# A hybrid decoder layer on eight cores: first x slice in two halves, and the sum of later keys carried as one row

**Profiler page.** How to read it: one execution, slowest core, us unless ns; L and a number is a source line. 1 busy time by engine, 2 the same in 40 slices (tenths; PEclk the granted TensorE clock), 3 DMA queues, 4 the chain that set the end, 5 groups by cost and what they waited for, 6 DMA issues and landing times.

```text
span 394.6 us, 6926 instructions; the slowest of 8 cores (391.8 to 394.6 us)
## 1 busy us (share of the span) xinstructions
PE 382.2 (97%) x2918; PEld 351.6 (89%) x2918; DVE 191.6 (49%) x418; ACT 114.5 (29%) x212; POOL 71.6 (18%) x113
## 2 busy tenths in 40 slices
PE   4999999999999999999999999999999999999993
PEld 4788878888699998999999999999999999999993
DVE  1895169920107557766666524312665555540003
ACT  3842120110204225253534260014532333240000
POOL 3230043000062211418643100013000000000000
PEclk9699999999999999999999999999999999999998
DMA  7999610191091408998893187985688886668701
GB/s 157 278 275 301 179 56 27 51 326 50 3 328 43 192 2 266 311 160 180 230 354 141 76 256 267 312 299 202 239 301 314 266 306 221 238 207 298 292 2 54
DMA packets 11614, 79.50 MB, mean 201 GB/s; under 512 B 2576, under 2 KB 3728, under 8 KB 7104
## 3 DMA queue, kind: packets, MB, share of 16 engines
q1 hardware_dynamic: 7632, 74.99, 59.2%
q10 hardware_dynamic: 3296, 2.31, 2.5%
q0 software_dynamic: 656, 1.76, 1.2%
HBM read 77.82 MB, written 1.24 MB: 200 GB/s over the span
## 4 chain that ended last, share of the span: by engine, by line
PE 95%; DMA 2%; DVE 1%; ACT 1%; issue 0%; POOL 0%; SPq 0%; DVEq 0%
PE ps L932 25%; PE ps L1137 20%; PE ps L872 12%; PE ps L916 11%; PE ps L1153 10%; PE ps L1119 4%; PE ps L1003 3%; PE ps L1028 2%; DMA ring<-w_in 2%; PE ps L1013 2%; PE ps L1018 2%; DVE sub L792 1%; PE ps L929 0%; PE ps L903 0%; PE ps L923 0%; PE ps L1068 0%
## 5 line engine op out<-in xcount | busy, mean ns | idle before, releaser
L1137 PE MATMUL ps<-h,ring 128*128 128x131 f32 x704 | 80.2, 275 | 0.3 <-ACT h L562 0.3
L1137 PEld LDWEIGHTS ps<-h,ring 128*128 128x128 f32 x704 | 79.8, 190 | 0.7 <-issue 0.5
L932 PE MATMUL ps<-h,ring 128*128 128x131 f32 (+2 forms) x640 | 79.8, 280 | 0.0
L932 PEld LDWEIGHTS ps<-h,ring 128*128 128x128 f32 x640 | 74.7, 189 | 4.7 <-issue 3.3
L1153 PE MATMUL ps<-g_t,ring 128*128 128x129 f32 x352 | 39.5, 274 | 0.0
L1153 PEld LDWEIGHTS ps<-g_t,ring 128*128 128x128 f32 x352 | 39.4, 191 | 0.0
L833 DVE SCALAR_TENSOR_TENSOR conv<-up_x,conv_p,conv 128x131 f32<-128x131 f32 x88 | 27.4, 353 | 14.0 <-ACT conv L574 13.2
L574 ACT ACTIVATE conv<-up_x,conv_p 128x131 f32<-128x131 f32 x44 | 19.6, 492 | 47.8 <-DVE up_x L823 47.8
L417 POOL TENSOR_SCALAR soft_hi<-soft 128x520 fp32r<-128x520 f32 x16 | 17.1, 1069 | 68.6 <-DVE soft L740 68.6
L517 ACT ACTIVATE soft<-zb 128x520 f32<-128x520 f32 x16 | 10.2, 639 | 61.6 <-DVE zb L703 61.6
L916 PE MATMUL ps<-w_lo,x_hi 128*128 128x512 f32 x64 | 25.3, 396 | 0.0
(11 more groups left out here) (176 smaller groups left out, 545.8 us busy)
## 6 DMA issues: line engine op xcount, KB each, us to landing
ring<-w_in SPq DMA_DIRECT2D x11, 2048.0 KB, 17.2
ring<-w_up SPq DMA_DIRECT2D x11, 2048.0 KB, 9.7
ring<-w_dn SPq DMA_DIRECT2D x8, 1408.0 KB, 6.9
ring<-w_br SPq DMA_DIRECT2D x3, 2048.0 KB, 9.8
x_raw<-x_keys SPq DMA_DIRECT2D x8, 513.0 KB, 9.5
ring<-w_out SPq DMA_DIRECT2D x2, 2048.0 KB, 10.5
ring<-w_in SPq DMA_DIRECT2D x8, 256.0 KB, 10.0
x_str<-x_keys ACTq DMA_DIRECT2D x1, 524.0 KB, 12.7
```

The source lines that it names most:

```text
L932: t = M(out, w[:, k, ct * P:(ct + 1) * P], x[:, k, cols], start=(k == 0), stop=(k == count - 1))
L1137: t = M(tiles(UP_BANKS[n % 4], 2, NQ)[:, i, :], panel(p, KT)[:, k, (2 * (n % 2) + i) * P:(2 * (n % 2) + i + 1) * P], h2[:, k, :], start=(k ...
```

**Old kernel.**

| what | value |
|---|---|
| median of 3 runs | 397.46 us (397.29 to 417.21) |
| profiled execution | 396.31 us, its span 394.6 us |
| busy: PE, PEld, DVE, ACT, POOL | 97%, 89%, 49%, 29%, 18% |
| chain that ended last | PE 95%, DMA 2%, DVE 1%, ACT 1% |
| of it the sums of later keys (L1013), of soft (L1018) | 2%, 2% |
| soft_lo on DVE (L753), 128x520, x16 | mean 1020 ns |
| granted TensorE clock, 5.0 to 9.4, 9.4 to 14, 14 to 18, 18 to 22 us | 1.00, 0.50, 0.72, 1.00 |
| x_raw<-x_keys, x8 | 513 KB each, 9.5 us to landing |
| ring<-w_in by slices, x8 | 256 KB each, 10.0 us to landing |

**Reference program.**

```python
def stick_breaking(q, k, v, bias, qpos):
    kpos = jnp.arange(k.shape[1])
    z = (jnp.einsum('bqhd,bkhd->bhqk', q, k).astype(jnp.float32) * SB_SCALE
         + bias.astype(jnp.float32)[None, :, None, None])
    mask = kpos[None, :] < qpos[:, None]
    log_rest = jnp.where(mask, jax.nn.log_sigmoid(-z), 0.0)
    after = lax.cumsum(log_rest, axis=3, reverse=True) - log_rest
    a = jnp.where(mask, jnp.exp(jax.nn.log_sigmoid(z) + after), 0.0)
    return jnp.einsum('bhqk,bkhd->bqhd', a.astype(v.dtype), v)
```

**Patch.** The first x slice comes in two halves, one on ScalarE's queue and one behind the first weights on SyncE's, which starts with the norm weights. TensorE does the products of the first slice half by half. The tiles later, later_hi, later_lo are gone: after the sums of step i-1 are in PSUM, VectorE takes the row of position 0 of the scores less zb (the whole sum so far), ScalarE writes its rounded part in row 0 of a tile carry and VectorE the rest in row 32; the rows from 64 on hold the bias and from 96 on its rest. One pair of matmuls with a matrix pick, whose rows 0, 32, 64 and 96 are 1, adds all of it.

```diff
+        carry = [sb(f"carry{i}", [P, 2, 2, NA], F32R, s_mix) for i in range(2)]
+        carry_row = sb("carry_row", [1, 2, 2, NA], F32, s_mix)
+        bias_t = sb("bias_t", [P, 2, 2, 2, NA], F32, s_mix)
...
 @block.sync
+            sp.dma_start(gains[:, :, :], norms).then_inc(id_in, 16)
             for k in range(KT):
...
-                sp.dma_start(x_raw[k % len(x_raw)][:, :], x_keys[:, k, :]).then_inc(x_in[k], 16)
+                if k:
+                    sp.dma_start(x_raw[k % len(x_raw)][:, :], x_keys[:, k, :]).then_inc(x_in[k], 16)
                 sp.dma_start(kw[:, k, :], w_in[W_K].rearrange("p (k n) -> p k n", k=KT)[:, k, :]).then_inc(kw_in[k], 16)
+                if k == 0:
+                    sp.dma_start(x_raw[0][:, HALF:TK], x_keys[:, 0, HALF:TK]).then_inc(x_late, 16)
 @block.gpsimd
...
+            G.memset(pick[:, :].bitcast(F32), 0.0).then_inc(pick_zero, 1)
+            pool.wait_ge(pick_zero, 1)
+            for row in CARRY_ROWS:
+                G.memset(pick[row:row + 1, :].bitcast(F32), 1.0).then_inc(pick_made, 1)
...
-                    G.tensor_scalar(later_hi[(i + 1) % 2][:, :, :, :], later[(i + 1) % 2][:, :, :, :], 1.0, 0.0, ALU.mult, ALU.add
-                                    ).then_inc(lhi_made, 1)
 @block.scalar
-            act.dma_start(gains[:, :, :], norms).then_inc(id_in, 16)
+            act.dma_start(x_raw[0][:, 0:HALF], x_keys[:, 0, 0:HALF]).then_inc(x_in[0], 16)
...
+                if k == 0:
+                    A(x_hi[:, 0, 0:HALF], x_raw[0][:, 0:HALF], ACT.Copy, scale=g_pre[:, 0:1]).then_inc(xhi_made, 1)
+                    act.wait_ge(x_late, 16)
+                    A(x_hi[:, 0, HALF:TK], x_raw[0][:, HALF:TK], ACT.Copy, scale=g_pre[:, 0:1]).then_inc(xhi_made, 1)
...
             def head_probs(i):
                 act.wait_ge(cum_ps, i + 1)
+                if (i + 1) % NT:
+                    act.wait_ge(carry_raw, carried(i + 1))
+                    act.wait_ge(rows_zero, 2 * ((i + 1) // NT) + 2)
+                    A(carry[(i + 1) % 2][0:1, :, :, :], carry_row[:, :, :, :], ACT.Copy).then_inc(carry_hi, 1)
                 A(flat(probs[i % 3][:, :, :, :]), scores(i), ACT.Exp).then_inc(a_made, 1)
 @block.vector
...
-                V.tensor_tensor(later_lo[i % 2][:, :, :, :], later0[:, g, :, :, :] if j == 0 else later[i % 2][:, :, :, :],
-                                later_hi[i % 2][:, :, :, :].bitcast(F32), ALU.subtract).then_inc(llo_made, 1)
+                if j:
+                    dve.wait_ge(cum_ps, i)
+                    V.tensor_tensor(flat(carry_row[:, :, :, :]), scores(i - 1)[0:1], flat(zb[(i - 1) % 3][0:1, :, :, :]), ALU.subtract
+                                    ).then_inc(carry_raw, 1)
+                if j < 2:
...
+                    V.memset(carry[i % 2][0:DH, :, :, :].bitcast(F32), 0.0).then_inc(rows_zero, 1)
+                    V.tensor_copy(carry[i % 2][DH:P, :, :, :], bias_t[DH:P, g, :, :, :]).then_inc(bias_hi, 1)
+                    dve.wait_ge(bias_hi, 2 * g + j + 1)
+                    V.tensor_tensor(carry[i % 2][96:P, :, :, :], bias_t[96:P, g, :, :, :], carry[i % 2][96:P, :, :, :].bitcast(F32),
+                                    ALU.subtract).then_inc(bias_lo, 1)
                 s = soft[i % 2][:, :, :, :]
                 dve.wait_ge(ln1_made, i + 1)
                 V.scalar_tensor_tensor(s, zb[i % 3][:, :, :, :], 0.0, s, ALU.max, ALU.add).then_inc(sp_made, 1)
-                if j < NT - 1:
...
-                    V.tensor_tensor(later[(i + 1) % 2][:, :, :, :], before, s, ALU.add).then_inc(later_made, 1)
+                if j:
+                    dve.wait_ge(carry_hi, carried(i))
+                    V.tensor_tensor(carry[i % 2][32:33, :, :, :], carry_row[:, :, :, :], carry[i % 2][0:1, :, :, :].bitcast(F32),
+                                    ALU.subtract).then_inc(carry_lo, 1)
 @block.tensor
+            pe.wait_ge(whi_made, 1)
+            for c in range(2):
+                pe.wait_ge(xhi_made, c + 1)
+                for ct in range(3):
+                    key_products(ct, 0, 0, (c,))
+                pe.wait_ge(xlo_made, c + 1)
+                for ct in range(3):
+                    key_products(ct, 0, 1, (c,))
+                pe.wait_ge(wlo_made, 1)
+                for ct in range(3):
+                    key_products(ct, 0, 2, (c,))
...
             def head_sums(i):
...
-                for part in (later_hi, later_lo):
-                    for hh in range(2):
-                        M(scores(i)[:, hh, :], neg_ones[:, :], flat(part[i % 2][:, :, :, :])[:, hh, :], start=False, stop=False,
-                          skip_group_check=True)
+                if j:
+                    pe.wait_ge(carry_lo, carried(i))
+                for hh in range(2):
+                    M(scores(i)[:, hh, :], pick[:, :], flat(carry[i % 2][:, :, :, :])[:, hh, :], start=False, stop=False,
+                      skip_group_check=True)
```

More of the change, by code:

```diff
@@ L147, in build @@
         neg_tri = sb("neg_tri", [P, P], F32R)
+        pick = sb("pick", [P, P], F32R)
         mask_b = sb("mask_b", [P, 2, 2, NA], BF16)
@@ L255, in build @@
         page_in = [sem(f"page_in{i}") for i in range(2 * NPG)]
-        (params_in, k_first, k_sum_made, sel_made, before_in, before_ps, before_made, vsg_made, pages_in, v_sum_made, k_raw, sq_added, stream_in, id_in, consts, masks, sq_made,
+        (params_in, pick_zero, pick_made, rows_zero, bias_hi, bias_lo, carry_raw, carry_hi, carry_lo, x_late, k_first, k_sum_made, sel_made, before_in, before_ps, before_made, vsg_made, pages_in, v_sum_made, k_raw, sq_added, stream_in, id_in, consts, masks, sq_made,
          ln_made, rs_made, k_left, v_ps, v_left, q_ps, q_made, qcol_made, bias_made, rows_made, z_ps, zb_made, abs_made,
-         exp_made, ln1_made, sp_made, later_made, cum_ps, a_made, av_ps, yc_made, side_ps, side_left, dec_qk, dec_z, dec_abs,
+         exp_made, ln1_made, sp_made, cum_ps, a_made, av_ps, yc_made, side_ps, side_left, dec_qk, dec_z, dec_abs,
          dec_e, dec_l, dec_sp, dec_cum, dec_arg, dec_exp, dec_av, dec_out, sgw_made, pool_step, pool_made, pool_part, gate_dve,
@@ L262, in build @@
          xlo_made, whi_made, wlo_made, sum_made, ss_key, k1_ps, kw_used, rt_part, rt_made, hsum_made, h_ready, state_in,
-         sphi_made, splo_made, lhi_made, llo_made, kv_stored, conv_stored, y_made) = (sem(n) for n in (
-            "params_in", "k_first", "k_sum_made", "sel_made", "before_in", "before_ps", "before_made", "vsg_made", "pages_in", "v_sum_made", "k_raw", "sq_added", "stream_in", "id_in",
+         sphi_made, splo_made, kv_stored, conv_stored, y_made) = (sem(n) for n in (
+            "params_in", "pick_zero", "pick_made", "rows_zero", "bias_hi", "bias_lo", "carry_raw", "carry_hi", "carry_lo", "x_late", "k_first", "k_sum_made", "sel_made", "before_in", "before_ps", "before_made", "vsg_made", "pages_in", "v_sum_made", "k_raw", "sq_added", "stream_in", "id_in",
             "consts", "masks", "sq_made", "ln_made", "rs_made", "k_left", "v_ps", "v_left", "q_ps", "q_made", "qcol_made",
-            "bias_made", "rows_made", "z_ps", "zb_made", "abs_made", "exp_made", "ln1_made", "sp_made", "later_made", "cum_ps",
+            "bias_made", "rows_made", "z_ps", "zb_made", "abs_made", "exp_made", "ln1_made", "sp_made", "cum_ps",
             "a_made", "av_ps", "yc_made", "side_ps", "side_left", "dec_qk", "dec_z", "dec_abs", "dec_e", "dec_l", "dec_sp",
@@ L272, in build @@
             "sum_made", "ss_key", "k1_ps", "kw_used", "rt_part", "rt_made", "hsum_made", "h_ready", "state_in", "sphi_made",
-            "splo_made", "lhi_made", "llo_made", "kv_stored", "conv_stored", "y_made"))
+            "splo_made", "kv_stored", "conv_stored", "y_made"))
         NPARAM = 9
@@ L312, in _ @@
                     sp.wait_ge(sq_made, k - len(x_raw) + 1)
-                    sp.wait_ge(xlo_made, k - len(x_raw) + 1)
-                sp.dma_start(x_raw[k % len(x_raw)][:, :], x_keys[:, k, :]).then_inc(x_in[k], 16)
+                    sp.wait_ge(xlo_made, k - len(x_raw) + 2)
+                if k:
+                    sp.dma_start(x_raw[k % len(x_raw)][:, :], x_keys[:, k, :]).then_inc(x_in[k], 16)
                 sp.dma_start(kw[:, k, :], w_in[W_K].rearrange("p (k n) -> p k n", k=KT)[:, k, :]).then_inc(kw_in[k], 16)
+                if k == 0:
+                    sp.dma_start(x_raw[0][:, HALF:TK], x_keys[:, 0, HALF:TK]).then_inc(x_late, 16)
             for p in (W_VV, W_SG, W_Q, W_U, W_A, *range(W_G, NPANEL)):
@@ L365, in _ @@
                 G.tensor_scalar(w_hi[:, k, :], panel(p, KT)[:, k, :], 1.0, 0.0, ALU.mult, ALU.add).then_inc(whi_made, 1)
+            G.memset(pick[:, :].bitcast(F32), 0.0).then_inc(pick_zero, 1)
+            pool.wait_ge(pick_zero, 1)
+            for row in CARRY_ROWS:
+                G.memset(pick[row:row + 1, :].bitcast(F32), 1.0).then_inc(pick_made, 1)
+                pool.wait_ge(pick_made, CARRY_ROWS.index(row) + 1)
             pool.wait_ge(params_in, 16 * NPARAM)
@@ L407, in _ @@
```

(67 more changed lines are left out.)

**Predicted.** TensorE, busy for 97% of the span, was taken to bound the kernel; 397.46 us less 3.5 us in the attention and 1.6 us at the start gave 392.4 us, range 389.4 to 395.5 us.

**After the run.** Run time went down by 1.3%.

The changed kernel takes 392.17 us (391.80 to 392.87, 6 runs) against 397.40 us: a ratio of 0.9871, with a 95% interval of 0.9858 to 0.9885. It is 5.2 us faster, or 1.3%; 392.4 us was forecast. The ratio leaves out one slow execution of the kernel before (417.21 us).

What follows compares the result with a forecast made beforehand.

Steps and rivals of the forecast that it cites:

- The main cause: Attention, TensorE: each of 16 steps loses one pair of 260-column matmuls, 0.24 us a step, 3.9 us in all.
- The chain of row, copy and Exp: Attention: row read, ScalarE's copy and Exp take 0.70, 0.60 and 0.60 us, leaving about 0.5 us before the next scores.
- The strongest way to slower: Attention: new chain over by 0.75 us in 14 carried steps, costing 10.5 us, giving 402.5 us; slower by over 2%: 0.03.
- The stall of the fill: Attention, steps 1 and 9: VectorE also fills the carry tile; 0.4 us of stall allowed in all.
- The start: First slice: w_hi's weights wait behind less of x; 1.6 us gained, counted out of 2.3 us.
- the lead: After the first slice: the early start should hold, since the second slice's weights are needed only much later; no size.
- The sum: Whole kernel: 397.46 us less 3.5 us (attention) and 1.6 us (start) gives 392.4 us.

**Why the prediction came out right, and which of its terms did not.**

The time came within 0.3 us of the forecast (392.17 against 392.4 us), but so close a hit was in part luck: two terms were off, in opposite directions.

**The main cause.** TensorE is busy through the whole attention, so each of the 16 steps gets shorter by the pair of matmuls that it loses, 0.24 us. This was forecast as 3.9 us, and it is the larger part of what was gained: with a second pair put back on a matrix of zeros, and all the rest of the change kept, the stage from the first scores to the w_out product grew by 3.64 us, from 129.85 to 133.49 us, and the kernel took 395.82 us, a ratio of 0.9979 to the kernel before against 0.9871 for the change. The work taken off GpSimd (71.6 to 58.9 us busy) brings nothing by itself: with the pair put back GpSimd was still free of it (61.2 us busy) and the gain was lost. VectorE had no less to do (191.6 us busy before, 195.9 us after).

**The chain of row, copy and Exp.** The prediction reckoned 0.70, 0.60 and 0.60 us and some 0.5 us of room before the next scores. Measured: 0.68, 0.63 and 0.58 us, and 0.6 us of room in the shortest steps. So outside the steps that fill the carry tile it costs nothing. With 1.1 us more on it (the row copied three times, the fill moved out of the way) six steps stalled, 0.5 us in five of them and 0.2 us in one, and the stage grew by 2.8 us. The strongest way to slower named in the prediction was a chain that runs over by 0.75 us in all 14 carried steps. It did not come about, and this run suggests that it charged too many steps: a chain 0.5 us too long for the six short steps left the others all but untouched.

**The stall of the fill: the step that failed.** The prediction allowed 0.4 us for filling the carry tile on VectorE in steps 1 and 9. It was 1.2 us, all of it in steps 9 and 10. The mechanism was the right one: with the fill moved to steps 2 and 3 the stage fell by 1.2 us to 128.67 us. The size was off, because the length of the fill was not set against the room. The three operations of the fill take 1.7 us, and they delay the whole chain that follows them: soft and soft_lo, then zb of the next step, which stands behind soft_lo on VectorE, then that step's Ln, then the row copy and the Exp, which stand behind the Ln on ScalarE. The Exp has 0.6 us of room, so about 1.1 us are left, and 1.2 us were lost; the 0.5 us of room in the prediction would have given the same. TensorE waits twice on the way, for soft_lo and for the Exp, but it is one delay: steps 9 and 10 together take 13.10 us on every core, however much of it falls in step 9. Steps 0 and 1 have long units of other work and hide their fill.

**The start.** Forecast 1.6 us, a figure chosen between nothing and 2.3 us; measured 1.9 us up to the first scores on the slowest core and 1.7 us on the mean. The start alone took 394.48 against 396.54 us. One profiled execution of each kernel leaves some tenths open: in the five kernels with the new start the slowest core reached its first scores at 115.36 to 116.02 us, in the three without it at 117.39 to 118.16 us. The cause given, that the first weights no longer wait behind the whole of x, is only part of it. With the weights ahead of a whole x slice w_hi is just as early, but TensorE then waits for x_hi, the first product comes at 10.2 us and all of the gain is gone: 394.25 us, against 393.50 us for the kernel with only the carried row. The early weights bring nothing without the early half of x; the early half without the early weights was not run. The prediction also said that the lead holds because the second slice's weights are needed much later. On the slowest core they are. On an early core of the kernel with only the start changed, which began at 6.84 us and ran the first slice at 2.4 GHz, they were not there, TensorE idled 2.48 us, and the clock was 1.2 GHz when it went on. The metric is the slowest core's, so this cost nothing here.

**The sum.** Attention 2.5 us instead of 3.5, start 1.9 instead of 1.6: 4.4 us, where the span fell by 4.5 us. The medians differ by 0.7 us more than that. The profiled execution of the kernel before took 396.31 us, 1.1 us less than its median, and that of the kernel after 391.84 us, 0.3 us less. Eleven executions of the kernel before on another chip spread from 395.14 to 397.91 us, so 0.7 us is within what single executions differ by; it helped the forecast to come so close.

**What to carry to other kernels.**

Where one engine is busy without a gap, price a change by that engine's start-to-start times, and then look for the shortest stretch in which the new chain must fit; here 0.6 us of room in six of sixteen steps decided what was free. A one-time job put on a helper engine inside such a chain costs its own length less that room, here 1.7 less 0.6 us, even when the wait shows up a step later on another engine; put it in a step that has slack. When a first operation needs two operands, look at both: here bringing the weights early alone only changed which of the two was waited for.

**What the runs showed of the hardware.**

- The half of x on ScalarE's queue, issued at 0.86 us, had landed when its x_hi began at 4.56 us, while the 256 KB of weights issued at 1.24 us as second on SyncE's queue took until 7.69 us, though 16 KB alone stood ahead of them. Before the change, with 513 KB ahead of them, they had taken until 9.42 us. So the transfer on a queue of its own was served beside the other queue's. How early it lands still depends on the load: before the change the 16 KB of norm weights, alone on ScalarE's queue, took 5.6 us and landed at 6.46 us, no sooner than the 513 KB of x on SyncE's; first on SyncE's queue they took 2.7 us. (The Trainium skill, "DMA: Bandwidth & Descriptors", section "Queues, rings and completion order", says that each DMA engine goes round between the queue rows that have work, a packet at a time; these times agree with it.)
- soft_hi on GpSimd took 935 ns on average after the change and 1069 ns before, and its shortest instances 0.62 us against 1.12 us where VectorE was at work beside it (as in step 9 after the change, from 182.60 us). Which operation of VectorE lengthens it was not tried.
- With only the start changed, TensorE's granted clock on core 0 was 2.4 GHz up to an idle time of 2.48 us and 1.2 GHz behind it (matmuls of 512 columns every 0.23 and every 0.45 us). In the changed kernel core 1 idled 2.67 us at the same place and stayed at 2.4 GHz, with a matmul every 0.25 us. So the same idle time can cost the clock or not.
